# Output projection and feed-forward of a hybrid decoder step: 64 tokens in two column groups of TensorE, the sample's row by VectorE

## The diff under test

From the output projection on, TensorE no longer computes the sample's row and uses no split. It takes the 64 prompt tokens twice over, with the two halves of the output columns, in PSUM partitions 0 to 63 and 64 to 127, as plain float32 products. VectorE multiplies each weight unit by the sample's scalar of each partition and accumulates (in PSUM or in SBUF); TensorE then sums the result over partitions in `to_columns`. A buffer comes free when both engines have used it. The norms of the prompt rows add their two halves by a matmul with `pair`. The output rows are stored as two halves and the sample's row apart.

```diff
 WHOLE = {start + i for start, count in (..., (N_GLU, 2),
-                                        (N_B, CT), (N_OUT, KC)) for i in range(0, count, 4)}
+                                        (N_B, CT)) for i in range(0, count, 4)}
 def is_split(n):
-    if n >= N_FF:
-        kind, c, i = ffn_order()[n - N_FF]
-        return kind == "w2" or i % 2 == 1 or c > 0
-    return n not in WHOLE
+    return n < N_OUT and n not in WHOLE
...
             def load(n):
                 if BEFORE[n] is not None:
                     sp.wait_ge(unit_used, BEFORE[n] + 1)
+                    if BEFORE[n] in BY_DVE:
+                        sp.wait_ge(sample_taken, BY_DVE.index(BEFORE[n]) + 1)
...
# VectorE
+            def sample_unit(n, out, x, first, last_out=None):
+                dve.wait_ge(w_in[SLOT[n]], 16 * NTH[n])
+                if taken[0]:
+                    dve.wait_ge(sample_taken, taken[0])
+                if first:
+                    ins = ts(out, W[SLOT[n]][:], x, None, ALU.mult)
+                else:
+                    ins = stt(out if last_out is None else last_out, W[SLOT[n]][:], x, out, ALU.mult, ALU.add)
+                ins.then_inc(sample_taken, 1)
+                taken[0] += 1
+            dve.wait_ge(mixw_ready, 2)
+            for k in range(KC - 1):
+                sample_unit(N_OUT + k, acc_out, mixT[:, k, OWN:T], k == 0)
+            dve.wait_ge(unit_used, N_OUT + KC)
+            tt(x1[:], xo[:], ps[:, 3, :], ALU.add).then_inc(x1_ready, 1)
...
+            sample_unit(N_OUT + KC - 1, acc_out, mixT[:, KC - 1, OWN:T], False, sums[:])
...
+            def sample_up(c, kind, units):
...
+                acc = ps[:, 7, 0:w]
+                for n in units:
...
+                    for k in range(per * i, per * i + per):
+                        src = W[SLOT[n]][:, w * (k % per):w * (k % per) + w]
+                        if k == 0:
+                            ins = ts(acc, src, hfs[:, k:k + 1], None, ALU.mult)
+                        else:
+                            ins = stt(up_s[:, c % 2, int(which), 0:w] if k == KC - 1 else acc, src, hfs[:, k:k + 1], acc, ALU.mult, ALU.add)
...
+            def sample_down(c):
+                dve.wait_ge(hids_ready, c + 1)
+                for i, n in enumerate(ffn_units("w2", c)):
+                    sample_unit(n, sums[:], hid_s[:, c % 2, i:i + 1], n == DOWN[0])
             for c in range(CHUNKS):
+                sample_up(c, "w1", ffn_units("w1", c))
+                half = len(ffn_units("w3", c)) // 2
+                sample_up(c, "w3", ffn_units("w3", c)[:half])
                 if c:
-                    hidden_low(c - 1)
+                    take_sample_hidden(c - 1)
+                sample_up(c, "w3", ffn_units("w3", c)[half:])
                 dve.wait_ge(silu_ready, c + 1)
-                stt(hidt[:, c % 2, 0:w], ps[0:T, 3 + 2 * (c % 2), 0:w], xcol[:, 0:1], sil[:, c % 2, 0:w], ALU.mult, ALU.mult).then_inc(hidt_ready, 1)
+                stt(hidt[:, c % 2, 0:w], ps[:, 2 + c % 2, w:2 * w], stat[:, 4:5], sil[:, c % 2, 0:w], ALU.mult, ALU.mult).then_inc(hidt_ready, 1)
+                if c:
+                    sample_down(c - 1)
...
# TensorE
+            def halves(out, n, x, w, start, stop):
+                for j in range(2):
+                    last = mm(out[OWN * j:OWN * j + OWN, :], x, w[:, n * j:n * j + n], start=start, stop=stop)
+                return last
+            def to_columns(out, sources, blocks):
+                for b in range(blocks):
+                    for g in range(4):
+                        for i, src in enumerate(sources):
+                            last = mm(out[32 * g:32 * g + 32, b:b + 1], src[:, P * b + 32 * g:P * b + 32 * g + 32], ones[:, 0:1],
+                                      start=i == 0, stop=i == len(sources) - 1)
+                return last
             pe.wait_ge(mixw_ready, 2)
-            dense((4, 5), rows(mixT), parts=MIX_PARTS)
+            for k in range(KC):
+                halves(ps[:, 3, :], HALF, mixT[:, k, 0:OWN], unit(), k == 0, k == KC - 1).then_inc(unit_used, 1)
...
             def turn_hidden(c):
...
+                pe.wait_ge(sample_taken, 1 + BY_DVE.index(ffn_units("w3", c)[-1]))
+                to_columns(ps[:, 5, 0:n], [up_s[:, c % 2, 0, :]], n)
+                to_columns(ps[:, 5, n:2 * n], [up_s[:, c % 2, 1, :]], n).then_inc(cols_done, 1)
...
                 if kind == "w2":
-                    for j in range(2):
-                        last = product(ps[0:T, 6 + j, :], (hidH[:, c % 2, i, :], hidL[:, c % 2, i, :]), w, slice(512 * j, 512 * j + 512), ...)
+                    last = halves(ps[:, 4, :], HALF, x, w, ...)
                 else:
-                        last = product(ps[0:T, 2 + 2 * (c % 2) + (kind == "w3"), 0:n], rows(hf)(k), w, slice(o, o + n), k == 0, k == KC - 1)
+                        last = halves(ps[:, 2 + c % 2, n // 2 * (kind == "w3"):n // 2 * (kind == "w3") + n // 2], n // 2, hf[:, k, :], w[:, o:o + n], k == 0, k == KC - 1)
+            pe.wait_ge(sample_taken, len(BY_DVE))
+            to_columns(ps[:, 5, 0:KC], [sums], KC).then_inc(cols_done, 1)
...
+            pe.transpose(ps[0:KC, 0, 256:256 + P], ys[:], ident).then_inc(x1_turned, 1)
```

More of the change, by code:

```diff
@@ L77 @@
          (N_FF + 8, range(AFTER_MERGE, SLOTS_END)))
-(H_OWN_PARTS, QUERIES_PARTS, HEADS_PARTS, S5_OUT_PARTS, S5_GLU_PARTS, MIX_PARTS, FFN_IN_PARTS) = range(1, 8)
+(H_OWN_PARTS, QUERIES_PARTS, HEADS_PARTS, S5_OUT_PARTS, S5_GLU_PARTS) = range(1, 6)
 X_PART = (0, 1, 2, 2, 3, 3, 4, 4)
 U_HALF = (PAST + T + 1) // 2
+HALF = D // 2
 CHUNK = 512
@@ L111, in ffn_count, with ffn_units @@
     return N_FF + 1 + max(n for n, u in enumerate(ffn_order()) if u[:2] == (kind, c))
+def ffn_units(kind, c):
+    return [N_FF + n for n, u in enumerate(ffn_order()) if u[:2] == (kind, c)]
+BY_DVE = [*range(N_OUT, N_UNITS)]
+DOWN = [n for c in range(CHUNKS) for n in ffn_units("w2", c)]
 WHOLE = {start + i for start, count in ((AT_Q, KC), (N_KT, KC), (N_O, KC), (N_GB, KC), (N_GA, KC), (N_A, KC), (N_GLU, 2),
-                                        (N_B, CT), (N_OUT, KC)) for i in range(0, count, 4)}
+                                        (N_B, CT)) for i in range(0, count, 4)}
 WHOLE |= set(AT_U) | {AT_Q + i for i in (0, 2, 4, 5, 6)} | set(range(N_V, N_V + KC))
 def is_split(n):
-    if n >= N_FF:
-        kind, c, i = ffn_order()[n - N_FF]
-        return kind == "w2" or i % 2 == 1 or c > 0
-    return n not in WHOLE
+    return n < N_OUT and n not in WHOLE
 SPLIT = [n for n in range(N_UNITS) if is_split(n)]
@@ L220, in build @@
         W = {s: sb(f"w{s}", [P, UNIT]) for s in range(RING)}
+        at = cursor[0]
         WH = [sb(f"w_high{s}", [P, UNIT], dt=F32R) for s in range(HIGHS)]
+        sums, = over(at, cursor[0] - at, [("sample_sums", [P, D])])
         def slots_over(at, size, first, count):
@@ L286, in build @@
         rD, ss, rr = hcol[:, 0:H], hcol[:, H:2 * H], hcol[:, 2 * H:3 * H]
-        xcol = sb("norm_columns", [T, 3])
+        stat = sb("norm_columns", [P, 6])
+        xs_col, x1s, hfs, ys = (sb(n, [P, KC]) for n in ("x_sample", "x1_sample", "ffn_in_sample", "y_sample"))
+        sil_s, hid_s = sb("silu_sample", [P, 4]), sb("hidden_sample", [P, 2, 4])
         qT = sb("q", [P, KC, T])
@@ L316, in build @@
             ("s5_states", [P, 2, PAIRS, NX]), ("tree_product", [P, 2, PAIRS, TREE]), ("tree_cross", [P, 2, PAIRS, TREE])])
[L317 to L320, removed]
+        sil, hidt, hid, up_s, gl, xsq2, W[AFTER_S5 + 1], W[AFTER_S5 + 2], W[AFTER_S5 + 3] = over(at, cursor[0] - at, [
+            ("silu", [P, 2, CHUNK // 2]), ("hidden_tokens", [P, 2, CHUNK // 2]), ("hidden", [P, 2, CHUNK // 2]),
+            ("up_sample", [P, 2, 2, CHUNK]), ("glu_tokens", [T, CT * P]), ("x_squares", [P, HALF])] + [(f"w{AFTER_S5 + 1 + i}", [P, UNIT]) for i in range(3)])
         at = cursor[0]
@@ L325, in build @@
         XT, = over(at, cursor[0] - at, [("x_tokens", [P, SC, D])])
-        xo, gf, x1, xr = over(at, cursor[0] - at, [(n, [T, D]) for n in ("x_own", "g_final", "x1", "x1_normed")])
+        xo, gf, x1, xr, pair, y_row = over(at, cursor[0] - at, [(n, [P, HALF]) for n in ("x_own", "g_final", "x1", "x1_normed")] + [
+            ("pair_sums", [P, P]), ("y_sample_rows", [KC, P])])
         at = cursor[0]
@@ L361, in build @@
             "part_in", "c_in", "xo_in", "unit_used", "const_ready"))
[L362 to L369, removed]
+        gate_rows, row_mms, den_mms, zero_ready, sq_ready, ms_done, roots, rb_ready, h_ready = (sem(n) for n in (
+            "gate_rows", "row_mms", "den_mms", "zero_ready", "sq_ready", "ms_done", "roots", "rb_ready", "h_ready"))
+        norm_ready, flog = (sem(n) for n in (
+            "norm_ready", "flog"))
+        rows_exp, smalls_ready, em_ready = (sem(n) for n in (
+            "rows_exp", "smalls_ready", "em_ready"))
+        e_ready, u_ready, stacked, q_ready = (sem(n) for n in (
+            "e_ready", "u_ready", "stacked", "q_ready"))
```

(214 more changed lines are left out.)

65 lines of the change are left out of this document (35 added, 30 removed).

## The program it belongs to

```python
# D_MODEL = 1024, D_FF = 2816, 512 prompt tokens, 8 sample rows of one token, all float32
yA = (jax.nn.sigmoid(o) * hA) @ w_a
yB = yS @ w_b
mix = (jax.nn.sigmoid(gA) * yA + jax.nn.sigmoid(gB) * yB) @ w_out
x = x + mix
hf = rmsnorm(x, g_ffn)
x = x + (jax.nn.silu(hf @ w_ff1) * (hf @ w_ff3)) @ w_ff2
y = rmsnorm(x, norm_final_g)
```

## The kernel as it stood

| | us |
|---|---|
| median of 2 runs | 425.17 (419.65 and 430.68) |
| profiled execution, its own time | 419.23 |
| profiled span, core 2 (the slowest) | 416.6 |
| spans of the eight cores | 410.0 to 416.6 |
| granted TensorE clock, mean of each core | 0.940 to 0.955 |
| TensorE busy over the span | 370.6 (89%) |
| VectorE busy | 249.6 (60%) |
| ScalarE busy | 197.0 (47%) |
| HBM read | 84.41 MB, 206 GB/s over the span |

### Its profile

The page is one execution under the profiler, slowest core; times in us unless marked ns, Lnnn a source line. Parts: engine busy times, 40 slices in busy tenths (PEclk is TensorE's granted clock), DMA queues, the critical chain, the costliest instruction groups (busy, mean ns, idle before and its releaser), DMA issues.

```text
span 416.6 us, 4651 instructions; the slowest of 8 cores (410.0 to 416.6 us)
## 1 busy us (share of the span) xinstructions
PE 370.6 (89%) x1734; PEld 233.3 (56%) x1734; DVE 249.6 (60%) x301; ACT 197.0 (47%) x285; POOL 150.3 (36%) x198
## 2 busy tenths in 40 slices
PE   3999781997899987997998999899999999999994
PEld 0386261863687735853653867484544555555582
DVE  2459999946330191394066322735666688888895
ACT  2633840368636022442036305532246777787774
POOL 3579995000009999999897000000010000000000
PEclk9899996889899989998999999996699999999998
DMA  7953741028200059949967921969999999999940
GB/s 180 313 198 119 247 135 44 23 91 248 93 0 2 0 167 264 334 146 304 310 217 209 296 108 39 313 210 233 327 347 285 320 305 353 325 330 304 337 170 26
DMA packets 23186, 86.19 MB, mean 207 GB/s; under 512 B 2688, under 2 KB 2944, under 8 KB 22524
## 3 DMA queue, kind: packets, MB, share of 16 engines
q1 hardware_dynamic: 22732, 84.59, 64.7%
q0 software_dynamic: 288, 1.22, 0.8%
q10 hardware_dynamic: 144, 0.10, 0.2%
HBM read 84.41 MB, written 1.48 MB: 206 GB/s over the span
## 4 chain that ended last, share of the span: by engine, by line
PE 62%; DVE 17%; DMA 9%; ACT 6%; issue 3%; SPq 0%; DVEq 0%; ACTq 0%
PE ps L1208 24%; PE ps L1206 6%; DVE w_low L862 6%; DMA w<-wst 4%; PE ps L1390 4%; PE ps L1363 3%; DMA x_tokens<-xtok 3%; ACT w_high L548 3%; PE ps L1353 3%; PE ps L1409 3%; DMA h_features<-xt 2%; PE ps L1257 2%; PE ps L1258 2%; PE ps L1431 2%; PE ps L1452 2%
## 5 line engine op out<-in xcount | busy, mean ns | idle before, releaser
L862 DVE TENSOR_TENSOR w_low<-w,w_high 128x1024 fp32r<-128x1024 f32 x105 | 139.4, 1352 | 66.7 <-ACT w_high L548 65.8
L548 ACT CAST w_high<-w 128x1024 fp32r<-128x1024 f32 x105 | 108.4, 1048 | 78.6 <-PE ps L1208 48.1
L1208 PE MATMUL ps<-w_high,rows_high 128*65 128x512 f32 (+1 forms) x124 | 51.8, 418 | 3.4 <-DVE w_low L862 3.4
L1208 PE MATMUL ps<-w_low,rows_high 128*65 128x512 f32 (+1 forms) x124 | 47.2, 381 | 0.0
L1208 PE MATMUL ps<-w_high,rows_low 128*65 128x512 f32 (+1 forms) x124 | 47.2, 380 | 0.0
L432 POOL TENSOR_TENSOR tree_product<-s_states,abar_powers 128x896 f32<-128x896 f32 (+11 forms) x16 | 19.6, 1224 | 59.0 <-ACT s_states L646 57.8
L1208 PEld LDWEIGHTS ps<-w_high,rows_high 128*65 128x65 f32 x124 | 17.1, 138 | 19.1 <-DVE w_low L862 6.8
L1208 PE MATMUL ps<-w_high,h_own_high 128*65 128x512 f32 x42 | 19.7, 468 | 7.8 <-DVE w_low L862 7.8
L436 POOL TENSOR_TENSOR s_states<-s_states,tree_product 128x896 f32<-128x896 f32 (+11 forms) x16 | 22.8, 1425 | 1.3
L1208 PEld LDWEIGHTS ps<-w_low,rows_high 128*65 128x65 f32 x124 | 17.0, 137 | 10.9 <-issue 3.2
L585 ACT COPY u_by_step<-u_before 32x224 f32<-32x224 f32 x32 | 18.9, 590 | 8.6 <-DVE u_own L902 7.9
(11 more groups left out here) (350 smaller groups left out, 667.8 us busy)
## 6 DMA issues: line engine op xcount, KB each, us to landing
w<-wst SPq DMA_DIRECT2D x140, 512.0 KB, 15.1
x_tokens<-xtok SPq DMA_DIRECT2D x1, 2048.0 KB, 14.2
h_features<-xt SPq DMA_DIRECT2D x3, 520.0 KB, 9.3
c_own_sample<-c_own SPq DMA_DIRECT2D x1, 1024.0 KB, 16.8
v_part_weights<-wv_part SPq DMA_DIRECT2D x1, 1024.0 KB, 9.9
c_part_samples<-c_part SPq DMA_DIRECT2D x1, 1024.0 KB, 9.9
out_cs<-c_part_samples POOLq DMA_DIRECT2D x1, 1024.0 KB, 9.8
h_features<-xt SPq DMA_DIRECT2D x2, 260.0 KB, 3.9
```

Of the source, the lines that this page charges most:

```text
L548: act.copy(WH[i % HIGHS][:], W[SLOT[n]][:]).then_inc(hi_ready, 1)
L862: return tt(to, whole, high.bitcast(F32), ALU.subtract)
L1208: last = mm(out, rows[r], w[part][:, cols], start=start and t == 0, stop=stop and t == 2)
```

## Forecast, written ahead of the run

VectorE was taken to bound the feed-forward: from about 314 us, 105 us of work ends at 419, and a 7 to 8 us tail gives a span of about 427; time 429.5 us, range 416 to 441.

## Timing with the edit

Slower: a run takes 2.3% more time than it did.

| | before | after |
|---|---|---|
| median | 419.23 us (10 runs) | 428.75 us (11 runs) |
| ratio to before | 1 | 1.0233, 95% interval 1.0209 to 1.0258 |
| profiled span, slowest core | 416.6 us (core 2) | 425.4 us (core 5) |
| first feed-forward work to the last | 313.3 to 409.8 us, TensorE | 312.9 to 418.8 us, VectorE |
| from there to the end of the span | 6.8 us | 6.6 us |

One of the ten runs of before took 430.68 us in a disturbed state; it was one of the two behind the first median of 425.17 us, and such runs (three of the seven of before in the experiments) are left out of all ratios. With ten runs the kernel before stands at 419.23 us, and the change makes it 2.3% slower. The profiled run of the changed kernel took 427.47 us, the fastest of its runs.

What follows compares the result with a forecast made beforehand.

Steps and rivals of the forecast that it cites:

- TensorE drops off the path: Feed-forward: two unsplit products a unit in overlapping column groups, about 0.9 us a unit, so TensorE no longer sets the pace.
- above 445 us: Time of the whole kernel forecast for the case that the two column groups do not overlap on TensorE.
- VectorE takes its place: Feed-forward: VectorE multiplies every unit by the sample's row; 99 us of operations plus 6 of handovers, 105 against 96.5 us.
- The extension from 512 and 256 to 1,024 columns: VectorE's scalar_tensor_tensor, 742 ns at 512 elements and about 475 at 256, taken to cost an estimated 1.27 us at 1024.
- the prompt's hidden products: Feed-forward on VectorE: six hidden products, counted as 4 us of the 99 us of operations.
- The start stays at about 314 us: Start of the feed-forward: output projection's eight VectorE units (10.5 us), remaining outer products and norm leave it as before.
- 7 to 8 us after VectorE's last product: End of the kernel: columns, norm, turn and store take 7 to 8 us more, against 6.8 before.
- The transfers are a second limit: Feed-forward: DMA engines are full, weights all landed by about 400 us; limit near 407 us for the whole span.
- strongest way to a faster kernel: Feed-forward: VectorE's long operations cost nearer 1 ns an element without fixed part, the DMA limit rules; time about 410 us.

## Afterwards

### Why the prediction was right

The main cause of the measured outcome (2.3% slower, 419.23 to 428.75 us) is the one that the prediction named: VectorE has to multiply each of the 66 feed-forward weight units by the sample's row, in a chain of dependent operations that takes 105.9 us from 312.87 to 418.76 us, where TensorE with the split products took 96.5 us. VectorE waited for nothing else in that time. With 20 of VectorE's 22 down products (those with w2 units) cut to 8 of 1,024 columns, and every wait kept, the kernel took 411.3 us (ratio 0.9799); with most of the up products (those with w1 and w3 units) cut too, 409.2 us (0.9747). Nothing else was changed in these runs, so this work of VectorE is shown to be what makes the change slower.

Point by point:

- *TensorE drops off the path, since the two column groups overlap and a unit costs it about 0.9 us.* Right: 0.86 us a unit at a granted clock of 1.00. Over the feed-forward the clock was 0.84 on average and TensorE busy for 77 of 106 us, more than 66 units of 0.9 us (59 us), and still under VectorE's 98. The prediction inferred the overlap from 64 small matmuls of the S5 output that last 220 ns each and start within one microsecond. The length proves nothing, as printed lengths overlap in one column group too (592 ns each, 0.44 us apart). The pace does: at 0.43 us for 512 columns, an estimate for 65 columns is 0.055 us, and 64 in turn would need 3.5 us. With nearly all products put on one column group, a unit took 1.76 us and the kernel 444.8 us (ratio 1.0581); the prediction had "above 445 us" for no overlap, so its bound was slightly high. The Trainium skill, page "TensorEngine Tiling (Array Packing)", section "Theoretical Speedup", gives a speedup of up to 2 times where the small dimension is at most 64. This case's trace agrees: 1.76 against 0.86 us.
- *VectorE takes its place with 99 us of operations and 6 us of handovers.* Right in the sum: the operations of the groups come to 60.3 us for up units at 512 columns, 7.8 us at 256, 27.7 us for the down units (21 of 1,283 ns and one of 745), and 4 us for the hidden products of prompt and sample, together about 100 us, and the chain from first to last is 105.9 us, 6 us more. These 6 us are a net figure: the engine is idle for 7.7 of the 106 us, and some independent operations overlap by about 0.1 us. The extension from 512 and 256 to 1,024 columns gave 1.27 us and the trace has 1.283. One term was priced with the wrong shape, to no effect: the prompt's hidden products are now 256 wide and take 479 ns each, not 742; the sample's own small products, not in the sum, take 217 ns each and filled the gap.
- *The start stays at about 314 us.* It was 312.9 us in the profiled run. The output projection is VectorE's there too: seven products of 1.30 us, 1.39 us apart, where TensorE was busy 7.5 of 13 us between 300 and 313 us.
- *7 to 8 us after VectorE's last product.* It was 6.6 us, to the end of the span. The start and this tail are each about 1 us under the estimate, so the span is 425.4 us where 427 was forecast. The profiled run was the fastest, though: over all recorded runs the slowest core's span has a median of 426.9 us, and the median time is 428.75 us where 429.5 was forecast. That it agrees within 1 us is closer than the terms were known: the prediction itself gave a slowdown of over 2% a chance of 0.50.
- *The transfers are a second limit, near 407 us of span.* Shown: with VectorE's up and down products cut the span was 406.5 us, and the last weights landed at 398.55 us. The prediction's strongest way to a faster kernel, about 410 us, needed VectorE operations without a fixed part. The same run gave that time (409.2 us), but only because the products were cut: the operations kept their fixed part, about 0.23 us at 8 columns.
- *That a buffer is now freed only when VectorE has used it too* was not in the sum. It cost nothing that can be seen: VectorE never waited for a weight in the feed-forward, and the last weights land at about 395 us in the changed kernel, against about 400 before.
- *Left out as well: TensorE's last products wait for VectorE.* With the down products alone cut, 13.4 us passed from VectorE's last up product to the end, 4.95 us of it in four down units of TensorE. In the changed kernel this wait was hidden: TensorE was done 1.9 us before VectorE.

For the size of such operations, the Trainium skill, page "VectorE: DVE Perf Modes", section "The TRN2 errata — SBUF-src ops pay a fixed extra latency per instruction", has (N + 151) / 0.96 ns for a float32 tensor_tensor of N columns. The subtraction of the splits, a tensor_tensor of 1,024 columns, agrees: 1,224 ns on average over the 76 from 260 us on in the kernel before. The scalar_tensor_tensor measured here lies 59 ns above that, 1,283 ns.

What the change can be worth at best is shown as well: with VectorE's products cut the weights' transfers set the end, at 409.2 us or 2.5% under the kernel before. With this traffic, taking work off TensorE could gain about that and no more, and the engine that takes the work over had 97 us for it before it lost. It got 106 us of it.

### What to carry to other kernels

When work is moved from the engine that sets the pace to another, add up the other engine's whole sum over that stretch, the fixed part and the handover of each dependent operation included, and compare it with the time that the stretch takes now and with the time that the transfers need at least. Here 118 operations of 0.49 to 1.28 us outweighed the saving on TensorE, 0.86 in place of 1.39 us a unit. The one row that TensorE had carried along with the 64 others became a full pass over every weight, on an engine that takes about 1.03 ns a column, all partitions at once (755 ns at 512 columns, 1,283 at 1,024). Shrinking each suspected operation with its waits kept tells apart cheaply which engine is the limit and what stands behind it.

### What the runs showed of the hardware

- Two float32 matmuls of 64 columns of the stationary, in different column groups, run fully side by side: 0.86 us for the four records of a unit against 1.76 us in one group, both at a granted clock of 1.00.
- The granted TensorE clock was lower where TensorE waited in between: on average 0.84 over the feed-forward of the changed kernel (busy 77 of 106 us), 1.00 in every window from 310 to 400 us before, where it was busy nearly throughout, and 1.00 in the windows of the kernel with one column group. With VectorE's up and down products cut TensorE was busy 70.7 of 85 us, at 0.97. Waiting alone does not tell them apart, but its pieces differ: in the changed kernel TensorE stood idle for up to 8.2 us at a time, and in the other its 25 waits for weights were of 1.5 us at most. Where the clock was 0.73, four down units took 4.95 us in place of 3.44.
- On VectorE, multiplying by a scalar in one operation (TENSOR_SCALAR, 512 columns, SBUF to PSUM) took 753 ns, as long as the multiply and add of three operands (755 ns); from SBUF to SBUF at 1,024 columns it took 745 ns, against 1,287 ns into PSUM. The following lines are from the changed kernel, groups by shape:

```profile
L1163 DVE TENSOR_SCALAR ps<-w,heads 128x1024 f32<-128x1024 f32 x1 | 1.3, 1287 | 0.0
...
L1163 DVE TENSOR_SCALAR sample_sums<-w,hidden_sample 128x1024 f32<-128x1024 f32 x1 | 0.7, 745 | 0.0
```
